# TensorE's branch in a mixture-of-experts layer: from ahead of the last pair to behind the down product of pair 13, the general path first, and the last norm's weights in one load

**Profiler page.** The page is one execution under the profiler, slowest core; times in us unless marked ns, Lnnn a source line. Parts: engine busy times, 40 slices in busy tenths (PEclk is TensorE's granted clock), DMA queues, the critical chain, the costliest instruction groups (busy, mean ns, idle before and its releaser), DMA issues.

```text
span 707.3 us, 8982 instructions
## 1 busy us (share of the span) xinstructions
PE 558.4 (79%) x3759; PEld 346.9 (49%) x3759; DVE 221.8 (31%) x537; ACT 82.1 (12%) x186; POOL 8.0 (1%) x19
## 2 busy tenths in 40 slices
PE   6999999999999999994764937649376493766973
PEld 5875558888998885441322403224032240323422
DVE  2367447858646563220202202022020210202101
ACT  2122213101012031000000000000000000000012
POOL 0000000000000000000000000000000000000000
PEclk9999999999999999997968979688796887968898
DMA  8998252420854898999999999999999999999993
GB/s 296 386 383 224 71 176 69 150 86 1 336 221 160 353 381 317 429 426 430 427 424 429 427 428 427 427 428 425 429 426 427 427 428 429 427 428 421 422 406 142
DMA packets 39805, 239.61 MB, mean 339 GB/s; under 512 B 4839, under 2 KB 7252, under 8 KB 26836
## 3 DMA queue, kind: packets, MB, share of 16 engines
q1 hardware_dynamic: 38332, 237.51, 82.5%
q10 hardware_dynamic: 1432, 1.51, 1.0%
HBM read 237.76 MB, written 1.25 MB: 338 GB/s over the span
## 4 chain that ended last, share of the span: by engine, by line
PE 57%; DMA 36%; SPq 3%; DVE 2%; issue 1%; ACT 0%; POOL 0%; DVEq 0%; ACTq 0%; POOLq 0%
DMA arena<-in_w_exp_up_dram 22%; DMA ring<-in_w_exp_up_dram 11%; PE bank L741 11%; PE bank L1612 9%; PE bank L1382 8%; PE bank L722 5%; PE bank L800 4%; PE bank L1396 4%; PE bank L1608 4%; SPq L504 3%; PE bank L1370 2%; PE bank L1456 2%; PE bank L779 2%; DMA arena<-in_w_exp_down_dram 2%; PE bank L1665 1%; PE bank L1645 1%
## 5 line engine op out<-in xcount | busy, mean ns | idle before, releaser
L741 PE MATMUL bank<-ring,arena 128*32 128x512 f32 x608 | 138.1, 692 | 62.6 <-DMA arena<-in_w_exp_up_dram 41.9
L741 PE MATMUL bank<-arena 128*32 128x512 f32 x416 | 121.2, 710 | 58.5 <-DMA ring<-in_w_exp_up_dram 44.4
L1061 DVE TENSOR_TENSOR arena<-bank,arena 128x256 f32<-128x256 f32 x32 | 13.6, 425 | 328.9 <-PE bank L722 328.9
L741 PEld LDWEIGHTS bank<-ring,arena 128*32 128x32 f32 x608 | 34.2, 125 | 107.7 <-issue 107.7
L741 PEld LDWEIGHTS bank<-arena 128*32 128x32 f32 x416 | 29.5, 128 | 111.5 <-issue 109.1
L722 PEld LDWEIGHTS bank<-arena 128*128 128x128 f32 x512 | 58.5, 192 | 14.1 <-issue 13.4
L722 PE MATMUL bank<-arena 128*128 128x64 f32 x512 | 61.0, 277 | 0.0
L1382 PE MATMUL bank<-arena,ring 128*128 128x256 f32 x256 | 56.5, 379 | 0.0
L1382 PEld LDWEIGHTS bank<-arena,ring 128*128 128x128 f32 x256 | 48.2, 190 | 7.4 <-issue 1.1
L1612 PE MATMUL bank<-ring,arena 128*128 128x256 f32 x192 | 42.9, 380 | 0.2 <-DVE arena L2014 0.2
L800 PE MATMUL bank<-arena 128*32 128x512 f32 x256 | 40.2, 595 | 0.0
(11 more groups left out here) (228 smaller groups left out, 535.5 us busy)
## 6 DMA issues: line engine op xcount, KB each, us to landing
ring<-in_w_exp_up_dram SPq DMA_DIRECT2D x17, 2048.0 KB, 39.2
ring<-in_w_exp_gate_dram SPq DMA_DIRECT2D x15, 2048.0 KB, 34.9
arena<-in_w_exp_gate_dram SPq DMA_DIRECT2D x13, 2048.0 KB, 35.2
ring<-in_w_exp_down_dram SPq DMA_DIRECT2D x13, 2048.0 KB, 30.5
arena<-in_w_exp_down_dram SPq DMA_DIRECT2D x13, 2048.0 KB, 30.6
arena<-in_w_exp_up_dram SPq DMA_DIRECT2D x12, 2048.0 KB, 39.3
ring<-in_w_in_dram SPq DMA_DIRECT2D x5, 2048.0 KB, 15.6
arena<-in_w_exp_down_dram SPq DMA_DIRECT2D x7, 1024.0 KB, 24.2
```

The costliest lines, as they stand in the source:

```text
L741: mm = nc.tensor.matmul(bank[6][32 * j:32 * j + 32, :], xe[:, k, SLOTS * e:SLOTS * (e + 1)], w[j][:, (k % 4) * 512:(k % 4 + 1) * 512], sta ...
```

**Old kernel.**

| what | value |
|---|---|
| time, median of 3 | 709.08 us (708.59 to 709.15) |
| the profiled execution's own time | 709.15 us |
| its span | 707.3 us |
| PE busy | 558.4 us (79%), 3759 matmul instructions |
| DVE / ACT busy | 221.8 us / 82.1 us |
| q1, the queue of the weights | 237.51 MB, 82.5% of 16 engines' span |
| q8 and q14, instruction loads | 32 and 9 packets, 0.52 and 0.07 MB |
| HBM read 237.76 MB, written 1.25 MB | 338 GB/s over the span |

**Computes.**

```python
comb = jnp.sum(jax.nn.one_hot(expert_ids, N_EXPERTS, dtype=f32) * gates[..., None], axis=1).astype(hz.dtype)
y = jnp.zeros_like(hz)
for e in range(N_EXPERTS):                       # 32 experts, d_model 1024, d_expert 512, top 2
    he = jax.nn.silu(hz @ w_exp_gate[l, e]) * (hz @ w_exp_up[l, e])
    y = y + comb[:, e:e + 1] * (he @ w_exp_down[l, e])
x = x + y.reshape(B, S, D_MODEL)
...
return rmsnorm(x, norm_final)                    # (D_MODEL,) weights
```

**Change tried.** TensorE's loop over the pairs now ends behind the down product of pair 13. The work of pair 14 and of what stands between it and the last pair becomes a function, `last_but_one`. The branch on the largest count stands ahead of it, and both arms hold a copy: the arm of the general path comes first in the program, the usual arm second. The weights of the last norm are one load of 8 rows of 512 bytes, issued by SyncE ahead of its waits for the start of the experts' part, instead of five smaller ones between the expert loads behind it. The other engines' code is as before.

```diff
             load_half(sp, N_PLACES - 1, 1)
+            sp.dma_start(gain_rows, norm_final.rearrange("(r c) -> r c", c=P)).then_inc(s_gain, 16)
             sp.wait_ge(s_begun, 1)
...
-            for i in range(N_PLACES + 4, LATE_HALVES[0][0] - 1):
-                wait_release(sp, i, 1)
-                load(sp, i)
-            gains_ = norm_final.rearrange("(r c) -> r c", c=P)
-            for lo, n, cols in ((0, 8, slice(0, 64)), (0, 4, slice(64, 128)), (4, 2, slice(64, 128)), (6, 1, slice(64, 128)),
-                                (7, 1, slice(64, 128))):
-                sp.dma_start(gain_rows[lo:lo + n, cols], gains_[lo:lo + n, cols]).then_inc(s_gain, 16)
-            for i in range(LATE_HALVES[0][0] - 1, LATE_HALVES[0][0]):
+            for i in range(N_PLACES + 4, LATE_HALVES[0][0]):
                 wait_release(sp, i, 1)
                 load(sp, i)
...
-            for G in range(LAST):
+            for G in range(LAST - 1):
                 if G == 2:
                     count = largest_count(pe)
                 if G:
                     pe.wait_ge(s_st, G)
                     gate_up(G)
+                hand_over(G)      # gather(G + 1), turn(G), turn_select, combine_all, as before
+                down(G)           # as before
-                if G == LAST - 2:
-                    pe.wait_ge(s_gain, 80)
-                    spread_gain(0)
-                    pe.wait_ge(s_gain_sb, 1)
+            pe.wait_ge(s_gain, 16)
+            spread_gain(0)
+            pe.wait_ge(s_gain_sb, 1)
+
+            def last_but_one():
+                pe.wait_ge(s_st, LAST - 1)
+                gate_up(LAST - 1)
+                hand_over(LAST - 1)
+                pe.wait_ge(s_st, LAST)
+                gate_up(LAST)
+                pe.wait_ge(s_h, LAST)
+                spread_gain(1)
+                pe.wait_ge(s_gain_sb, 2)
+                turn(LAST)
+                pe.wait_ge(s_sg, LAST + 1)
+                turn_select(bank[6]).then_inc(s_stt, 1)
+                down(LAST - 1)
+                pe.wait_ge(s_st, LAST + 1)
+                pe.wait_ge(s_h, LAST + 1)
+                pe.wait_ge(s_o, LAST)
+                combine_all().then_inc(s_comb, 1)
...
-            with pe.If(count <= SLOTS):
+            with pe.If(count > SLOTS):
+                last_but_one()
+                general_blocks(pe, general)
                 last_pair()
             with pe.Else():
-                general_blocks(pe, general)
+                last_but_one()
                 last_pair()
```

More of the change, by code:

```diff
@@ L830, in moe_pe, with hand_over @@
             taken(pe, "cnt", "dve")
-            for G in range(LAST):
[L832 to L837, removed]
+            def hand_over(G):
                 reached(pe, s_o, G)
@@ L844, in moe_pe, with down @@
                     combine_all().then_inc(s_comb, 1)
[L845 to L853, removed]
+            def down(G):
                 pe.wait_ge(s_h, G + 1)
@@ L858, in moe_pe @@
                     down_half(f2, w).then_inc(read, 1)
-                if G == LAST - 2:
-                    pe.wait_ge(s_gain, 80)
-                    spread_gain(0)
-                    pe.wait_ge(s_gain_sb, 1)
[L863 to L866, removed]
+            for G in range(LAST - 1):
+                if G == 2:
+                    count = largest_count(pe)
+                if G:
+                    pe.wait_ge(s_st, G)
+                    gate_up(G)
+                hand_over(G)
[20 more added lines that the diff above has]
+                combine_all().then_inc(s_comb, 1)
             def general(G, pair, blk):
```

**Effect.** Change in run time: -0.24%.

The change makes the kernel faster by about a quarter of a per cent: 707.28 us, the median of 20 runs (705.99 to 708.81), against 708.95 us for the kernel before (20 runs, 707.88 to 710.39). The ratio is 0.9976, with a 95% interval of 0.9969 to 0.9982. The forecast of 708.9 us, with a range down to 707.6, was too high.

The account below looks back on a forecast made before the run. The prediction took the experts' weights on saturated DMA engines to bound the kernel. Its terms, 0 from the branch, 0 from the spread and -0.2 us from the loads, led to 708.9 us, 8 in 10 between 707.6 and 710.2.

Parts of the forecast that it names:

- The stream of weights bounds the kernel: Where the change acts, experts' weights keep 16 DMA engines busy at 420 to 426 GB/s; the change moves no byte.
- The old branch lies in a gap of 0.71 us: Between last combine and last pair's first product: branch costs at most 0.71 us, removal gives about 0 at the end.
- the sum: Total forecast effect on the time: 0 from the branch, 0 from the spread, -0.2 us from the loads.
- The jump into the second arm: At the new branch, before pair 14's up matrix: about 7 us of TensorE idle should hide the jump.
- The witness: ScalarE's jump over its general path within 4.83 us before its copy at 692.96, starting on time, as evidence.
- the way to a slower kernel: Instruction reloads after a jump hold up one DMA engine by 1 to 2 us: 710.6 us; slower by over 0.2%: 0.19.
- The longer idle: At pair 14's gate and up: low clock may last longer, costing up to 1 us of matmuls that later waits absorb.
- The five small loads: The norm's weights, 4 KB, leave the saturated stream of weights: a gain estimated under 0.3 us, -0.2 in the sum.

Follow-up runs that it names:

- the first comparison: The kernel after the change against the kernel before, 20 runs each: 707.28 us against 708.95 us, ratio 0.9976.
- the second: The kernel after, unchanged, run again beside the kernel before on one chip: 707.53 us (12 runs) against 709.16 us (17 runs), ratio 0.9984.

**Why the prediction was wrong.**

**The stream of weights bounds the kernel, and the change moves none of it.** Right in the main. The rate was 418 GB/s from 640 to 655 us and 419 from 655 to 661 us, around the new branch (421 and 422 before), and the last weights landed at 695.73 us instead of 696.08. It left out the end, where no weights stream any more and the output's stores are the last work; the gain lay there.

**The old branch lies in a gap of 0.71 us and its removal gives 0 at the end.** This is the step that failed. At the place looked at, the traces agree with it: without any branch TensorE still waited there, for 0.72 us, for weights. But the branch was priced only where it is taken or not taken. An `If` with two arms has a second cost, at the end of the first arm, where the engine has to jump over the second one. The forecast left that jump out of the sum altogether, since TensorE has no more work behind it. It cost nothing on TensorE and 1.9 us at the end of the kernel, where instruction loads met the stores.

**The main cause.** In the kernel before, TensorE jumps over the general arm behind its last product, a jump of 3.80 us that loads two blocks of 16 KB of instructions. The second block was moved at 702.67 us, just as the output was being stored, and took 1.52 us. Behind it one DMA engine moved its share of the output alone, at about 23 GB/s after some 370 GB/s on all, and the end of the kernel waits for that engine. From the first store's issue to the end of the span it took 6.4 us before and 4.5 us after. With the arms of the new kernel exchanged, so that the jump is again at the end, that was 6.65 us and the kernel took 708.50 us. With no branch at all on TensorE in the old kernel it was 4.5 us and 706.53 us, against 709.18 us for the old kernel on the same chip. Over all profiled executions the stretch was 6.04 to 6.65 us in the three that had an instruction packet there, and 4.5 us in the five that had none. The trace doesn't number the DMA engines, so that the late one is the one that carried the instructions is inferred, from these eight and from the packets: in the kernel before, 15.7 packets of the output were under way on the mean beside the instruction packet and 16.4 ahead of it, and the last ones ran one at a time.

The Trainium skill, "Runtime: NRT & Kernel Launch", section "Instruction fetch mechanics", says that instructions come in blocks of 16 KiB over a DMA queue of the sequencer's own, and that a taken branch to a target outside what is loaded forces such a load before work goes on. The traces agree on both: the packets of q8 are 16 KB each, and one of them lies inside each of the long jumps: behind the last product in the kernel before (3.80 us), behind pair 13's down in the kernel after (6.42 us), and ahead of the last pair with the arms exchanged in the old kernel (6.19 us).

**The jump into the second arm is hidden in 7 us of idle.** Right for TensorE, and too simple for the time. The jump took 6.42 us of an idle of 9.80 us, and pair 14 began when its weights were there. The witness was a wrong one all the same: ScalarE's branch around its general path took 0.06 us, so that ScalarE was back in time within 4.83 us said nothing of a jump of 6.42 us. But with the branch and the general path's code taken out of the new kernel it took 706.46 us, against 707.53 us with it on the same chip: 1.07 us, where the forecast had 0. The forecast named instruction loads among the weights as the way to a slower kernel, at 1 to 2 us. The size is at the lower end of that, but the mechanism is not shown: in the profiled executions the last weights landed at 695.45 us with the jump and at 695.75 us without. From the medians the whole adds up as follows. Taking away the jump at the end gives 1.97 us (708.50 us in the new kernel with its arms exchanged, whose only jump is the one at the end, and 706.53 us in the old kernel with no branch, 706.46 in the new), the jump behind pair 13's down takes 1.07 us back, and the new kernel with its arms exchanged is 0.68 us faster than the old one (708.50 and 709.18 us), though both have the jump at the end. That makes 1.58 us, against 1.67 us measured in the first comparison and 1.63 us in the second. The 0.68 us belongs to the branch's new place and the one early load together, which on its own gave 0.22 us; what the rest comes from is open, so a cost of the old branch in its own place, of up to some 0.7 us, isn't ruled out.

**The longer idle lowers the clock of pair 14's first matmuls, at no cost to the end.** Right in its outcome. The gate and up of pair 14 took 9.75 us instead of 8.76 on the chain, with a clock of 0.52 granted over 6 us (0.71 before), which is the 1.2 GHz level almost throughout, after 9.80 us of idle instead of 3.56. The release of the places came 1.2 us later, and the weights still landed no later. That the length of this last idle sets the clock is not shown: with the arms exchanged in the old kernel it was 4.48 us, and the clock of the same 6 us was 0.50.

**The five small loads are worth under 0.3 us.** Not contradicted. The one early load alone gave 708.96 us against 709.18, a ratio of 0.9995 (0.9986 to 1.0004), which can't be told from nothing.

So the sign of the sum was right and its size was not: -0.2 us forecast, -1.67 us measured, for want of one jump at the end of an arm. The sign was luck: the -0.2 us was for the five small loads, and the gain came from elsewhere.

**What to carry to other kernels.**

A branch has to be priced at both of its ends: at the compare, and at the end of the arm that comes first, where a jump over the other arm is made even if the condition falls through. Put the usual arm last, so that it runs into the end of the program, and put its one jump where the engine idles for longer than a jump takes (here 6.2 to 6.4 us). It isn't free there (1.07 us by the medians), but with the order alone changed, and the jump in the open, the kernel took 712.28 us. An engine that has finished its work isn't harmless: look at which instruction loads it still causes, and whether they meet the last stores.

**What the runs showed of the hardware that was not expected.**

- One instruction packet of 16 KB among the output's packets delayed the end by 1.9 us, though the packet itself took 1.52 us (the one before it, alone, 0.93 us). The reading is that it delays one of 16 engines and that the end waits for the last of them; the tail at 23 GB/s after some 370 fits that.
- The same collision took two forms. It showed as a longer wait for the output (4.6 and 4.9 us instead of 2.8), or as a last store that can't be issued (2.85 us for three issues instead of 1.33) with the usual wait of 2.8 us behind it.
- A jump cost time even where its engine waited for something else: 1.07 us by the medians for one that TensorE had 9.80 us to hide. No trace shows by what way.
- ScalarE, VectorE and SyncE also branch around their general path, each in under 0.1 us by the records of their branches in the kernel before (0.06, 0.07 and 0.06 us), while TensorE's jumps took 3.3 to 6.4 us.
